# Cache pages written to every fourth partition instead of 32 neighbouring ones, with blocks of keys picked out by strided views

## The chip, the core and the metric

The program runs on one core of a Trainium2 chip. The core has a matrix engine (TensorE, PE in the profile; its weight loads are PEld), a vector engine (DVE), a scalar engine (ACT), GpSimd (POOL) and a sync engine (SP), which here only issues transfers from device memory (HBM) to the on-chip memory (SBUF). SBUF has 128 partitions; the output of matmuls goes to PSUM, eight banks. The metric is device time in microseconds, lower is better; the kernel before took 1801.51 us (median of 3 runs, 1799.30 to 1806.93).

## The reference, cut to what matters

One layer of a decoder: norm and modulation, an input projection, an HGRN2 recurrence beside block-sparse attention (MoBA), a gated merge and output projection, then a mixture of 32 experts. It serves 512 prompt tokens and 8 sample sequences of 8 tokens. The change touches only the attention of the 8 sample sequences over their cached past:

```python
# 8 sequences, 8 heads, 8 new tokens each; past of 2048 = 16 pages of 128 keys; a block is 2 pages (256 keys)
blk_score = jnp.einsum('nhtd,nbhd->nhtb', qf, blk_mean)      # q . mean of each of the 8 blocks
_, idx = lax.top_k(blk_score, k_sel)                         # 3 best blocks per query
phys = page_table[..., logical]                              # pages lie anywhere in the pool
ks = cache_k[phys, hi]; vs = cache_v[phys, hi]               # (n, h, t, 3 * 256, d)
scores.append(jnp.einsum('nhtd,nhtkd->nhtk', qf, ks))
p = jax.nn.softmax(jnp.concatenate(scores, axis=-1), axis=-1)
```

A page of the cache is (8 heads, 128 keys, 64 numbers) of float32: 256 KB of keys and as much of values. All of it is read: 8 sequences x 16 pages x 2 x 256 KB = 67 MB.

## The kernel before, in words

All engines run a program written out by hand, with semaphores between them. A ring of four slots of 2 MB in SBUF takes, one after the other, the weights of the modulation, of the input projection, then the cache, then more weights. The cache phases stand in `SAMPLE_PHASES`: keys of pair 0, keys 1, values 0, keys 2, values 1, keys 3, values 2, values 3, where a pair is two sequences. A phase has four loads (c = 0 to 3), each 2 MB: four pages of each of the two sequences. 32 loads make 256 transfers of 256 KB. The first four loads (32 transfers) are issued long before, near 262 us; the other 28 loads follow from 543 us on.

SP issues them in `load_pages` (L342 to L353). For each sequence of the pair it reads four page numbers from SBUF into registers (L349), and then issues four transfers (L353), one page each. A transfer has a page number in a register, so the source address is known only at run time. A slot's partition holds, for each sequence and head, four consecutive keys of a page (4 x 64 numbers, 1 KB in one run); 32 partitions hold a page. Page q of the four goes to the 32 partitions from 32q on, and the order of issue is q = 0, 2, 1, 3. SP waits for `used[slot]` before it fills a slot again: in a key phase PE gives it after the last transpose of the load, in a value phase after the last matmul with it.

For a key load PE turns the keys (`turn_keys`, 32 transposes, L1099) into four PSUM banks, ACT (L727) and DVE (L1664) copy them to SBUF, PE multiplies them with the queries (`score`, 64 matmuls, L1124) and ACT copies the scores into `S` (`take_scores`, L737), summing each block as it goes. Between the copies of a load, ACT does the score copies of the load before. Column x of a tile of `S` belongs to partition x of the slot; so a block (two pages) is a run of 64 columns there, for each of the four keys r of a partition. DVE then chooses blocks (`choose_blocks`, L1598 to L1632: maxima by block at L1606 and L1608, ranks, a bias that puts refused blocks to zero), ACT takes the exponentials block by block (`exps`, L746), and DVE normalizes. In a value phase PE turns the probabilities (L1152), ACT and DVE copy them to `PT` (L773, L1677), and PE multiplies them with the values (L1167), whose partitions have the same order.

After the pages SP loads the two branch projections (L399) and the gate columns of the input projection (L396); the gates' matmuls (L1196) begin with the third of these four loads.

Of the kernel before, what the change touches and what calls it, by code (L numbers as in the profile page):

```python
# [17 lines left out]
ALU = mybir.AluOpType  # L18
ACT = mybir.ActivationFunctionType
AX = mybir.AxisListType.X  # L20


P = 128
# [51 lines left out]
def part(t, at, *dims):  # L75

    n = 1
    for d in dims:
        n *= d
    v = t[:, at:at + n]  # L80
    if len(dims) == 1:
        return v
    names = "abcde"[:len(dims)]
    return v.rearrange("p (" + " ".join(names) + ") -> p " + " ".join(names), **dict(zip(names, dims)))


def bass_hybrid_step(nc, x_prompt, x_sample, c_prompt, c_sample, cache_k, cache_v, state_hgrn, page_table,
# [6 lines left out]
    with ExitStack() as ctx:  # L94
        def sb(name, cols, dt=F32):
            return ctx.enter_context(nc.sbuf_tensor(name, [P, cols], dt))

        def sem(name):
            return ctx.enter_context(nc.semaphore(name))

        ps = [ctx.enter_context(nc.psum_tensor(f"bank{i}", [P, 512], F32)) for i in range(8)]


        arena = sb("arena", 6 * CHUNK + 4608 + 5120 + 17408)
        ringA = 0
        SC = 4 * CHUNK
# [46 lines left out]
        S = [part(arena, SC + a, 4, 4, P) for a in (4608, 2048)]  # L153
# [46 lines left out]
        sm = sb("sm", 40)  # L200
# [21 lines left out]
        fill = [sem(f"slot{s}_filled") for s in range(6)]  # L222
# [68 lines left out]
        sbias, ssum, soff, bm8, rank8 = (blk[:, a:a + 9] for a in (0, 9, 18, 36, 45))  # L291
# [1 line left out]
        bs8 = mx[:, 32:40]  # L293
        nm1, m1_ = (blk[:, a:a + 1] for a in (54, 55))
        rs1 = blk[:, 56:57]
        bmr = sm[:, 8:40]
        gt8, eq8 = (part(arena, SC + 7808 + a, 8, 8) for a in (0, 64))
        ybuf = [part(arena, 2 * D * t, 2 * D) for t in range(NT)]
        fgain = part(arena, 2 * D * NT, D)
# [42 lines left out]
        def load_pages(eng, what):  # L342

            kind, p, c = what
            slot, cache = where[what][0], cache_k if kind == "k" else cache_v
            dst = ring[slot].rearrange("p (n h c) -> p n h c", n=2, h=BH)
            for n in range(2):
                j = (2 * p + n) * 16 + 4 * c
                _ins, pgs = nc.values_load_multi_w_load_instructions(  # L349
                    pages[0:1, j:j + 4], engines=[mybir.EngineType.SP], min_val=0, max_val=cache.shape[1] - 1)  # L350
                for q in (0, 2, 1, 3):
                    src = cache[0, bass.ds(pgs[q], 1)].rearrange("o h (i r) d -> i (o h) (r d)", r=4)
                    eng.dma_start(dst[32 * q:32 * q + 32, n], src).then_inc(fill[slot], 16)  # L353

        block = ctx.enter_context(nc.Block())

        def rows(t):
            return P if t < PT_ else NSMP
# [240 lines left out]
        def _(act):  # L599
# [89 lines left out]
            for t in range(NT):  # L689
                act.wait_ge(oat_mm, t + 1)  # L690
                r = rows(t)
                act.activation(oaT[:, :, t * P:t * P + r], ps[t % 2][:, 0:4 * r].rearrange("p (k t) -> p k t", t=r),
                               ACT.Copy).then_inc(oat_r, 1)
            for u in range(2 * NT):
                x, t = (qT, kT)[u // NT], u % NT
                r = rows(t)
                act.wait_ge(qkt_mm, u + 1)
                cols = slice(t * P, t * P + r)
                src = ps[2 + u % 2][:, 0:4 * r].rearrange("p (k t) -> p k t", t=r)
# [6 lines left out]
            for u in range(PT_ * BH):  # L706
                i = u // BH
# [19 lines left out]
                    act.activation(keyT[n][hp], ps[hp][:, :], ACT.Copy).then_inc(keyA, 1)  # L727

            def block_of(p, b):
                return S[p % 2][:, b // 2, :, 64 * (b % 2):64 * (b % 2) + 64]  # L730

            def take_scores(p, c):
                act.wait_ge(qks, 4 * p + c + 1)
                for k in range(2):
                    for a in range(2):
                        at = 8 * a + 2 * c + k
                        act.activation(S[p % 2][:, c, a::2, 64 * k:64 * k + 64],  # L737
                                       ps[4 + 2 * a + c % 2][:, 0:256].rearrange("p (r b x) -> p b r x", r=2, b=2)[:, k], ACT.Copy,
                                       accum_out=bs16[p % 2][:, at:at + 1])
                    act.drain().then_inc(ss_ev, 1)  # L740

# [57 lines left out]
            for t in range(NT):  # L799
                act.wait_ge(x2_r, t + 1)  # L800
                square(res, t)
                r = rows(t)
# [564 lines left out]
        def _(v):  # L1367
            TT, TSC, STT, CP = v.tensor_tensor, v.tensor_scalar, v.scalar_tensor_tensor, v.tensor_copy
            RED = v.tensor_reduce
# [35 lines left out]
            for c in range(12):  # L1405
                slot, _f, n = where[("ada", c)]
# [81 lines left out]
            for x in range(AH * NL):  # L1488
# [5 lines left out]
                h, n = x // NL, LEVELS[x % NL]  # L1494
# [23 lines left out]
            for h in range(AH):  # L1518
# [10 lines left out]
                for k in range(2):  # L1529
                    x = st1[h % 2][:, 4 * k:4 * k + 4, :]  # L1530
# [11 lines left out]
            for t in range(NT):  # L1542
                for h in range(AH):
                    r, cols = rows(t), slice(h * P, (h + 1) * P)
# [6 lines left out]
            for s_ in range(NU + 3):  # L1551
                if s_ < NU:
                    i = s_ // BH
# [7 lines left out]
                if 1 <= s_ <= NU:  # L1561
# [4 lines left out]
                    n = (u // BH + 1) * P  # L1566
                    CP(probT[u % 2][:, 0:n], ps[2 + u % 2][:, 0:n]).then_inc(pt_r, 1)
                if s_ >= 2 and (s_ - 2) % BH == BH - 1:
                    i = (s_ - 2) // BH
# [13 lines left out]
            for half in range(2):  # L1583
                for h in range(BH):
                    src, dst = slice(64 * (h % 2), 64 * (h % 2) + 64), slice(64 * half, 64 * half + 64)
# [13 lines left out]
            def choose_blocks(p, step):  # L1599

                sn, bs = snew[p % 2], bs8
                if step == 0:
                    v.wait_ge(ss_ev, NBLK * (p + 1))
                    RED(nm1, sn, AX, ALU.max)
                    TT(bs8, bs16[p % 2][:, 0:8], bs16[p % 2][:, 8:16], ALU.add)
                    RED(bmr, S[p % 2].rearrange("p c r (b x) -> p (c r b) x", b=2), AX, ALU.max)  # L1606
                    v.drain()
                    RED(bm8[:, 0:8].rearrange("p (c b) -> p c b", b=2), bmr.rearrange("p (c r b) -> p c b r", r=4, b=2), AX, ALU.max)  # L1608
                    v.drain()
                if step == 1:  # L1610
                    bj = bs.unsqueeze(1).to_broadcast([P, 8, 8])
                    bi = bs.unsqueeze(2).to_broadcast([P, 8, 8])
                    TT(gt8, bj, bi, ALU.is_gt)
                    TT(eq8, bj, bi, ALU.is_equal)
                    v.drain()
                    TT(eq8, eq8, C["tie"].rearrange("p (i j) -> p i j", j=8), ALU.mult)
                    v.drain()
                    TT(gt8, gt8, eq8, ALU.add)
                    v.drain()
                    RED(rank8[:, 0:8], gt8, AX, ALU.add)  # L1620
                    v.drain()
                    TSC(soff[:, 0:8], rank8[:, 0:8], float(TOPK), -BIG, ALU.is_ge, ALU.mult)
                    v.drain()
                    TT(bm8[:, 0:8], bm8[:, 0:8], soff[:, 0:8], ALU.add)
                    v.drain()
                    RED(m1_, bm8[:, 0:8], AX, ALU.max)
                    v.drain()
                    TT(m1_, m1_, nm1, ALU.max)
                    v.drain()
                    TSC(sbias[:, 8:9], m1_, -0.125, None, ALU.mult)  # L1630
                    v.drain()
                    TSC(sbias[:, 0:8], soff[:, 0:8], sbias[:, 8:9], None, ALU.add).then_inc(sb_r, 1)  # L1632
# [18 lines left out]
            for kind, p in SAMPLE_PHASES:  # L1651
                if kind == "k":
                    for c in range(4):
                        s_ = 4 * p + c
                        for n in range(2):
                            for hp in (2, 3):
                                if n and hp == 3:
                                    slot, _f, u = where[("k", p, c)]
# [13 lines left out]
                else:  # L1672
# [5 lines left out]
                    if p == 2:  # L1678
                        for step in range(2):
                            choose_blocks(3, step)  # L1680
                        norm_probs(3)
# [9 lines left out]
            for m in range(KD):  # L1691
                v.wait_ge(g_r, m + 1)
                v.wait_ge(pr_mm, m + 1)
                for k in range(2):
                    x = sig[2 * (m % 2) + k]
# [24 lines left out]
            for t in range(NT):  # L1720
                r = rows(t)
# [136 lines left out]
            for c in range(2 * NT):  # L1858
                k, t = c // NT, c % NT
# [172 lines left out]
```

## Time and profile before

| what | us |
|---|---|
| median of 3 runs | 1801.51 |
| profiled execution, its own time | 1806.49 |
| span of that execution in the trace | 1804.7 |
| PE busy in it | 1557.8 (86%) |
| ACT, DVE busy in it | 365.1, 486.1 |
| pages loaded and used, in the trace | 543 to 804 |

The page of the profile gives, for the whole span, busy times and, in 40 slices of 45 us, the busy share of each engine, the granted clock of TensorE, the busy share of the 16 DMA engines and what they moved. A view by stretches (windows) gives the same for any stretch. A view of waits says which engine stood for which. The DMA share can pass 1.0, since packets overlap on an engine.

### The profile page before, as it was taken

The numbers are of one execution on the slowest core, as the hardware profiler recorded it, in microseconds if no ns is written. First come the engines' busy times: TensorE is split into PE (matmuls) and PEld (weight loads), VectorE is DVE, ScalarE is ACT, GpSimd is POOL, SyncE is SP. The second block draws the span as 40 slices with busy tenths as digits, with TensorE's granted clock in tenths as the row PEclk, the third lists the DMA queues.
The fourth block names the chain that finished last, engine by engine and source line by source line (L and its number), as shares of the span: only waits on it lengthen the run. The fifth ranks groups of instructions, "written<-read, shape, count | busy, mean of one in ns | idle before, by whom it ended". The sixth has DMA issues, their size and how long they took to land.

```text
span 1804.7 us, 38427 instructions
## 1 busy us (share of the span) xinstructions
PE 1557.8 (86%) x15605; PEld 958.4 (53%) x15605; DVE 486.1 (27%) x1079; ACT 365.1 (20%) x905; POOL 266.6 (15%) x356
## 2 busy tenths in 40 slices
PE   6999999987778576549999898599999999999990
PEld 1257455555556454326777546455555555555550
DVE  0110466554575143300111123411111111111115
ACT  2021223422435242300000103111111111111113
POOL 0000122551120000010000000022222222222220
PEclk9999999996899797869999996599999999999995
DMA  9941212232029999992010208079999999999944
GB/s 320 334 168 47 94 40 54 47 71 76 6 45 217 241 263 239 237 303 66 33 61 1 93 0 314 21 282 364 380 363 359 365 367 376 378 375 379 372 176 169
DMA packets 198160, 365.30 MB, mean 202 GB/s; under 512 B 13691, under 2 KB 79469, under 8 KB 197494
## 3 DMA queue, kind: packets, MB, share of 16 engines
q1 hardware_dynamic: 184774, 340.05, 58.8%
q0 software_dynamic: 13296, 24.05, 4.7%
q8 instruction: 57, 0.93, 0.2%
q14 instruction: 33, 0.27, 0.1%
HBM read 358.51 MB, written 22.41 MB: 211 GB/s over the span
## 4 chain that ended last, share of the span: by engine, by line
PE 73%; SPq 11%; DMA 5%; issue 4%; DVE 4%; DVEq 1%; ACT 1%; POOL 0%; ACTq 0%; POOLq 0%; PEldq 0%
PE bank L1314 19%; PE bank L1337 10%; PE bank L933 10%; SPq L353 7%; PE bank L1196 6%; PE bank L897 4%; PE bank L1246 4%; PE bank L930 3%; PE bank L1213 3%; SPq L349 3%; PE bank L1323 2%; PE bank L957 2%; DMA arena<-in_w_in_dram 1%; PE bank L1296 1%; PE bank L1259 1%
## 5 line engine op out<-in xcount | busy, mean ns | idle before, releaser
L1314 PE MATMUL bank<-arena 128*32 128x256 f32 x6336 | 356.6, 381 | 1.5 <-DVE arena L1898 0.8
L1314 PEld LDWEIGHTS bank<-arena 128*32 128x32 f32 x6336 | 203.4, 110 | 138.4 <-issue 9.4
L1337 PE MATMUL bank<-arena 128*32 128x256 f32 x3168 | 184.6, 381 | 0.0
L933 PE MATMUL bank<-arena 128*128 128x512 f32 (+1 forms) x400 | 176.4, 595 | 0.3 <-PE bank L930 0.3
L1907 DVE COPY arena<-bank 128x256 f32<-128x256 f32 x99 | 42.1, 425 | 415.8 <-PE bank L1314 415.8
L566 POOL DMA_INDIRECT y_rows<-arena,cur_s x99 | 98.1, 991 | 273.7 <-ACT arena L833 175.0
L1196 PE MATMUL bank<-arena 128*128 128x288 f32 x512 | 128.3, 412 | 11.2 <-DMA arena<-in_w_in_dram 11.2
L1337 PEld LDWEIGHTS bank<-arena 128*32 128x32 f32 x3168 | 96.0, 110 | 66.1 <-issue 5.5
L1196 PEld LDWEIGHTS bank<-arena 128*128 128x128 f32 x512 | 98.7, 193 | 39.3 <-issue 8.3
L933 PEld LDWEIGHTS bank<-arena 128*128 128x128 f32 (+1 forms) x400 | 69.9, 179 | 89.8 <-issue 89.1
L827 ACT ACTIVATE arena<-bank 128x128 f32<-128x128 f32 x99 | 27.4, 277 | 350.3 <-PE bank L1323 350.2
L897 PE MATMUL bank<-arena 128*9 128x512 f32 x192 | 87.9, 613 | 10.7 <-DMA arena<-in_w_ada_dram 10.7
L1167 PE MATMUL bank<-arena 128*32 128x256 f32 x512 | 46.1, 523 | 58.5 <-DMA arena<-in_cache_v_dram 58.5
L1099 PE MATMUL bank<-cst,arena 128*128 128x128 f32 x512 | 66.0, 292 | 19.1 <-DMA arena<-in_cache_k_dram 13.2
L1099 PEld LDWEIGHTS bank<-cst,arena 128*128 128x128 f32 x512 | 62.0, 151 | 25.3 <-DMA arena<-in_cache_k_dram 15.1
L477 POOL TENSOR_TENSOR arena<-arena 128x512 f32<-128x512 f32 (+1 forms) x28 | 43.7, 1563 | 193.6 <-ACT arena L643 192.3
L1246 PE MATMUL bank<-arena 128*128 128x512 f32 (+1 forms) x160 | 69.1, 593 | 1.5 <-DMA arena<-in_w_out_dram 1.5
L833 ACT ACTIVATE arena<-bank 128x256 f32<-128x256 f32 x99 | 38.1, 385 | 144.8 <-PE bank L1337 144.8
L1167 PEld LDWEIGHTS bank<-arena 128*32 128x32 f32 x512 | 21.4, 142 | 80.5 <-issue 77.0
L1213 PE MATMUL bank<-arena 128*128 128x288 f32 x256 | 63.5, 407 | 0.6 <-PE bank L1196 0.6
L930 PE MATMUL bank<-arena 128*128 128x288 f32 x256 | 62.6, 407 | 1.2 <-DVE arena L1402 0.9
L1697 DVE TENSOR_TENSOR arena<-arena,bank 128x288 f32<-128x288 f32 x32 | 12.4, 449 | 184.7 <-PE bank L1213 184.7
(322 smaller groups left out, 1698.3 us busy)
## 6 DMA issues: line engine op xcount, KB each, us to landing
arena<-in_w_gate_dram SPq DMA_DIRECT2D x33, 2048.0 KB, 12.5
arena<-in_w_up_dram SPq DMA_DIRECT2D x33, 2048.0 KB, 18.1
arena<-in_w_down_dram SPq DMA_DIRECT2D x33, 2048.0 KB, 17.9
arena<-in_cache_k_dram SPq DMA_DIRECT2D x128, 256.0 KB, 7.3
arena<-in_cache_v_dram SPq DMA_DIRECT2D x128, 256.0 KB, 7.7
arena<-in_w_ada_dram SPq DMA_DIRECT2D x12, 2048.0 KB, 10.3
arena<-in_w_in_dram SPq DMA_DIRECT2D x11, 2048.0 KB, 7.9
out_dram<-arena POOLq DMA_DIRECT2D x8, 512.0 KB, 3.4
```

The lines of the kernel that those rows point to most:

```text
L353: eng.dma_start(dst[32 * q:32 * q + 32, n], src).then_inc(fill[slot], 16)
L566: g.indirect_dma_start(out=y_quarters, in_=yj[par][q], in_offset=None, out_offset=bass.IndirectOffsetOnAxis(ap=cur_s[par][:, q:q + 1], axi ...
L897: ins = MM(ps[6 + n % 2][0:NCOND, :], cT[:, k * NCOND:(k + 1) * NCOND], w[:, k, :], start=(k == 0), stop=(k == KD - 1))
L930: ins = MM(ps[in_bank[u]][:, 0:T // 2], w[:, k, m * P:(m + 1) * P], hT[:, k, cols], start=(k == 0), stop=(k == KD - 1))
L933: ins = MM(ps[in_bank[u]][0:rows(v), :], hT[:, k, v * P:v * P + rows(v)], w[:, k, :], start=(k == 0), stop=(k == KD - 1))
L1099: ins = TR(ps[hp][:, (2 * o + r) * P:(2 * o + r + 1) * P], keys[:, n, 2 * hp + o, P * r:P * r + P], ident)
L1167: ins = MM(ps[6 + n][r0:r0 + 32, 256 * (e % 2):256 * (e % 2) + 256], PT[:, c, n * BH + h].rearrange("p r t -> p (r t)"), vals[:, n, h, :], ...
L1196: ins = MM(bank, w[:, k, (m % 4) * P:(m % 4 + 1) * P], hT[:, k, cols], start=(k == 0), stop=(k == KD - 1))
L1213: ins = MM(bank, w[:, k, m * P:(m + 1) * P], x[:, k, cols], start=(k == 0), stop=(k == 3))
L1246: ins = MM(ps[banks[u % 4]][0:r, :], merged[:, k, t * P:t * P + r], w[:, k, :], start=(k == 0), stop=(k == KD - 1))
L1314: ins = MM(ps[2 + q % 2][ROWS * m:ROWS * m + ROWS, 0:256], xgT[par][:, k, ROWS * q:ROWS * q + ROWS], w[:, k, 256 * (m % 2):256 * (m % 2) + ...
L1337: ins = MM(ps[6 + q % 2][ROWS * m:ROWS * m + ROWS, 0:256], hid[q][:, c, ROWS * half:ROWS * half + ROWS], w[:, 2 * half + c, DQ * m:DQ * m ...
```

## The change

A page is now written to partitions q, q + 4, q + 8, ..., q + 124 instead of 32q to 32q + 31, and the four pages are issued in the order 0, 1, 2, 3. Since partition x now belongs to page x mod 4, a block (pages 0 and 1, or 2 and 3) is in `S` every fourth column and its neighbour: pairs of columns with a step of four. The score copies on ACT read PSUM and write `S` through such views, and the exponentials run over them in place; the number of elements is as before. DVE's maxima take three steps instead of two: over every fourth column (64 results, kept in the arena), over the four keys r (16), over the two pages (8).

```diff
-        bmr = sm[:, 8:40]
+        bmr = part(arena, SC + 7936 + 128, 64)
+        bmp = sm[:, 8:24]
...
-                for q in (0, 2, 1, 3):
+                for q in range(4):
                     src = cache[0, bass.ds(pgs[q], 1)].rearrange("o h (i r) d -> i (o h) (r d)", r=4)
-                    eng.dma_start(dst[32 * q:32 * q + 32, n], src).then_inc(fill[slot], 16)
+                    eng.dma_start(dst[q:P:4, n], src).then_inc(fill[slot], 16)
...
             def block_of(p, b):
-                return S[p % 2][:, b // 2, :, 64 * (b % 2):64 * (b % 2) + 64]
+                return S[p % 2][:, b // 2].rearrange("p r (i b g) -> p b r i g", b=2, g=2)[:, b % 2]
...
-                        act.activation(S[p % 2][:, c, a::2, 64 * k:64 * k + 64],
-                                       ps[4 + 2 * a + c % 2][:, 0:256].rearrange("p (r b x) -> p b r x", r=2, b=2)[:, k], ACT.Copy,
+                        act.activation(S[p % 2][:, c, a::2].rearrange("p r (i b g) -> p b r i g", b=2, g=2)[:, k],
+                                       ps[4 + 2 * a + c % 2][:, 0:256].rearrange("p (r i b g) -> p b r i g", r=2, b=2, g=2)[:, k],
+                                       ACT.Copy,
                                        accum_out=bs16[p % 2][:, at:at + 1])
...
-                    RED(bmr, S[p % 2].rearrange("p c r (b x) -> p (c r b) x", b=2), AX, ALU.max)
+                    RED(bmr.rearrange("p (y g) -> p y g", g=4), S[p % 2].rearrange("p c r (i g) -> p (c r) g i", g=4), AX, ALU.max)
                     v.drain()
-                    RED(bm8[:, 0:8].rearrange("p (c b) -> p c b", b=2), bmr.rearrange("p (c r b) -> p c b r", r=4, b=2), AX, ALU.max)
+                    RED(bmp.rearrange("p (c g) -> p c g", g=4), bmr.rearrange("p (c r g) -> p c g r", r=4, g=4), AX, ALU.max)
+                    v.drain()
+                    RED(bm8[:, 0:8], bmp.rearrange("p (b g) -> p b g", g=2), AX, ALU.max)
                     v.drain()
```

On DVE the step stands between the key copies of a phase's first load (L1664 before, L1668 after) and those of its second. Before, for pair 0 (`blk` and `sm` are small tiles; `bm8` lies in `blk`, `bmr` in `sm`):

```order
L1664 COPY arena<-bank 128x512 x4
L1604 TENSOR_REDUCE blk<-arena 128x1
L1605 TENSOR_TENSOR mx<-mx 128x8
L1606 TENSOR_REDUCE sm<-arena 128x32
L1608 TENSOR_REDUCE blk<-sm 128x8
L1664 COPY arena<-bank 128x512 x4
```

And the same place after, where `bmr` lies in the arena and `bmp` in `sm`:

```order
L1668 COPY arena<-bank 128x512 x4
L1606 TENSOR_REDUCE blk<-arena 128x1
L1607 TENSOR_TENSOR mx<-mx 128x8
L1608 TENSOR_REDUCE arena<-arena 128x64
L1610 TENSOR_REDUCE sm<-arena 128x16
L1612 TENSOR_REDUCE blk<-sm 128x8
L1668 COPY arena<-bank 128x512 x4
```

The copies on either side stay where they were, with one small reduction more between them; nothing else changes its place on any engine, and no wait on a semaphore is added or taken away.

## Rows read from the trace of the kernel before

**Rows 1.** The page, 40 slices of 45 us: DMA's busy tenths, and GB/s.

```profile
DMA  9941212232029999992010208079999999999944
GB/s 320 334 168 47 94 40 54 47 71 76 6 45 217 241 263 239 237 303 66 33 61 1 93 0 314 21 282 364 380 363 359 365 367 376 378 375 379 372 176 169
```

**Rows 2.** Waits from 543 to 804 us: total us, times, longest us.

```profile
PE bank L1167 <- DMA arena<-in_cache_v_dram: 58.5, 12, 7.3
...
PEld bank L1099 <- DMA arena<-in_cache_k_dram: 15.1, 5, 4.5
PE bank L1099 <- DMA arena<-in_cache_k_dram: 13.2, 5, 4.4
```

**Rows 3.** Windows: engines' busy us; the last three columns PEclk, DMA share, GB/s.

```profile
545.00:600.00 55.00, 42.45 (x777) 34.72 (x760) 26.61 (x51) 30.48 (x110) 0.27 (x1) 1.00 1.11 229
...
640.00:650.00 10.00, 8.35 (x121) 7.09 (x119) 7.63 (x21) 6.30 (x24) 0.00 (x0) 1.00 1.11 306
...
700.00:750.00 50.00, 29.75 (x539) 23.62 (x537) 23.94 (x58) 24.22 (x85) 0.00 (x0) 0.93 1.13 237
750.00:795.00 45.00, 21.26 (x273) 11.90 (x273) 3.00 (x5) 1.83 (x4) 0.00 (x0) 0.69 1.11 243
795.00:815.00 20.00, 9.85 (x132) 7.10 (x133) 0.92 (x2) 1.88 (x2) 8.79 (x13) 0.50 1.04 397
1400.00:1440.00 40.00, 40.00 (x696) 23.48 (x691) 5.39 (x14) 5.57 (x16) 11.17 (x15) 1.00 1.01 364
```

**Rows 4.** Timeline of SP, first three batches from 543 us: start, us, instruction.

```profile
544.90 1.82 SPq L353 DMA_DIRECT2D arena<-in_cache_k_dram  x4
...
548.26 1.82 SPq L353 DMA_DIRECT2D arena<-in_cache_k_dram  x4
...
551.65 1.81 SPq L353 DMA_DIRECT2D arena<-in_cache_k_dram  x4
```

**Rows 5.** SP's instructions by line, 540 to 600 us, then L353 whole: ns min/median/max.

```profile
L349 SPq TENSOR_LOAD <-pages x14: 295/299/503, 543.2 to 597.4; - x14
...
L353 SPq DMA_DIRECT2D arena<-in_cache_k_dram x128: 316/317/1668, 262.2 to 712.6; - x128
...
DMA to landing us min/median/max: 3.0/7.4/12.3
```

**Rows 6.** Waits of SP for engines, 543 to 784 us: total us, times, longest.

```profile
SPq L349 <- PE bank L1099: 147.4, 1, 147.4
```

**Rows 7.** Timeline of PE, three pieces: start, us, instructions, idle before and releaser.

```profile
550.62 1.96 PE L1124 MATMUL bank<-arena 64*32 64x256 f32 x64 [0.99 <-ACT arena L727]
552.51 3.71 PE L1099 MATMUL bank<-cst,arena 128*128 128x128 f32 x32
557.22 1.96 PE L1124 MATMUL bank<-arena 64*32 64x256 f32 x64 [0.99 <-ACT arena L727]
...
603.61 3.66 PE L1167 MATMUL bank<-arena 128*32 128x256 f32 x64
...
795.99 3.64 PE L1167 MATMUL bank<-arena 128*32 128x256 f32 x32 [6.56 <-DMA arena<-in_cache_v_dram]
...
813.37 10.51 PE L1196 MATMUL bank<-arena 128*128 128x288 f32 x32 [8.26 <-DMA arena<-in_w_in_dram]
```

**Rows 8.** Groups by line: out<-in, shapes, count, busy us, mean ns, idle before.

```profile
L727 ACT ACTIVATE arena<-bank 128x512 f32<-128x512 f32 x64 | 36.9, 597 | 65.5 <-PE bank L1099 63.7 <-issue 1.7
...
L737 ACT ACTIVATE arena<-bank 128x128 f32<-128x128 f32 x64 | 17.1, 274 | 4.1 <-PE bank L1124 2.3
...
L746 ACT ACTIVATE arena<-arena,blk 128x256 f32<-128x256 f32 x32 | 16.3, 508 | 8.6 <-DVE blk L1632 6.8
...
L1606 DVE TENSOR_REDUCE sm<-arena 128x32 f32<-128x2048 f32 x4 | 9.1, 2279 | 0.0
...
L773 ACT ACTIVATE arena<-bank 128x512 f32<-128x512 f32 x8 | 4.8, 596 | 5.2 <-PE bank L1152 5.2
...
L1608 DVE TENSOR_REDUCE blk<-sm 128x8 f32<-128x32 f32 x4 | 0.7, 186 | 0.3
```

## The prediction, made before the changed kernel ran

> **What bounds the kernel now.** I read the page's slices first. From slice 13 to 18 the DMA engines are busy all the time and yet move only 217 to 303 GB/s, where slices 28 to 38 move 359 to 380 [rows 1]. These slices are the cached pages, and the waits say that this is what PE stands for there: 58.5 us before the matmuls with values and 13.2 before the transposes of keys (15.1 on the weight side, the same stretches) [rows 2]. The windows sharpen it. Pages come at 229 to 243 GB/s with a busy share above 1.1, so the engines are not idle, they are slow. In the 20 us after the last page, with weights in the same queue, the rate is 397, and with experts' weights 364 [rows 3]. Two things differ between a page and a weight transfer: a page goes to 32 neighbouring partitions and not to 128, and its runs are 1 KB and not 2 or 4. The one window that speaks on these two is 640 to 650 us: the same page transfers, with the same 1 KB runs, at 306 GB/s. So the length of a run does not hold the rate at 237; something between the transfers does, and it can let go.
>
> The stage is the 28 loads that follow 543 us: 28 x 2.097 MB = 58.7 MB. The first is issued at 544.9 [rows 4], and PE gets the last value load at 795.99 [rows 7]: 251 us, 234 GB/s.
>
> **What the next bound is.** SP takes its time for the issue too. Batches of four transfers start at 544.90, 548.26 and 551.65, while the queue is still empty and nothing holds SP back: 3.375 us for a batch of 1.049 MB, or 311 GB/s [rows 4]. An issue itself is 317 ns by the median and up to 1668 where the queue pushes back; the rest of a batch is the load of the page numbers (299 ns for the read, and the register work behind it) [rows 5]. The window at 306 GB/s lies just under this pace [rows 3]. So once transfers go faster than 311 GB/s, SP's own program is the bound, and I do not count on more.
>
> **The change part by part.**
>
> *The pages.* A transfer keeps its bytes, its 1 KB runs and its 32 partitions; only their places change, over the whole of SBUF instead of a quarter. What that is worth the trace does not show. Bounds: nothing (237 GB/s stays), and SP's pace (311). I take the second, since the nearest rows on either side of the difference (397 and 364 over 128 partitions, 306 for pages in one window) lie at or above it.
>
> The Trainium skill, page "SBUF — State Buffer", section "Door 1: The DMA port swizzle", says that a transfer's rate goes by how many of 16 ports its partitions reach, that any 32 neighbours reach eight, and gives 218 GB/s as their asymptote; the trace's 229 to 243 agree with it within a tenth. By its map, every fourth partition reaches all 16. So by this rule the ceiling doubles, SP's pace decides and 52 us are gained (below); by the length of the runs alone nothing would be gained. The same section says that transfers to two halves hardly help each other, so by it the order 0, 2, 1, 3 could not cure the crowding; no run here shows that yet.
>
> The sum at SP's pace. A load of 2 MB is two batches, 6.75 us. SP starts at 543.2 [rows 5]; before that it stood 147.4 us for its first slot, and in the whole stage never again [rows 6]. Eight loads fill the rest of the ring's lead: 543.2 + 8 x 6.75 = 597.2. The ninth goes into the slot of the first value load, which PE has to use first. That work does not wait for pages today: its two first loads together run at 603.61 for 3.66 us [rows 7], so the first is done at 605.4. SP now waits there, 597.2 to 605.4: about 8 us, a wait that is not in the trace of before. From 605.4 on there are 20 loads: 135 us, to 740.4. The shortest landing is 3.0 us [rows 5], so the last page is there near 744, against 795.9: **52 us earlier**.
>
> Does PE keep up? A key load takes 6.6 us of PE when its pages are there (550.62 to 557.22 from score to score) [rows 7]: just under 6.75. A value load is half of the 3.66 us, 1.8 at full clock and 3.64 at half [rows 7]. A phase of values thus lasts some 14 us (with 6 for probabilities ahead of it) against 27 of loading, and gives back what a phase of keys loses. Slots come free before SP asks for them from then on: the second to fourth value slots at about 607, 609 and 611, asked for at 612, 619 and 626.
>
> Behind the stage nothing changes in size: two branch weights and the gates' columns follow in the same queue, and PE waits 8.26 us for the third of these [rows 7]. That chain hangs on the end of the pages, in the queue as on PE, so it moves with them. At the granted clock of 0.50 there, the level of 1.2 GHz [rows 3], the first gates take 10.51 us; should the clock be higher, the next weights are late instead, and I count nothing.
>
> *The score copies and exponentials.* 64 score copies of 274 ns and 32 exponentials of 508 [rows 8] get runs of two numbers. No row has such runs. The nearest have runs of eight in a turned order (L773, 596 ns) and cost what plain ones do (L727, 597) [rows 8]: lower bound nothing, and nothing is below it since elements stay the same in number. From 597 against 274 ns an element costs 0.84 ns; if all took double, a copy costs 108 ns more, a load (four copies, between ACT's two pairs of key copies, on the chain to the next score) 0.43 us. Only the eight key loads ahead of 605.4 count, since afterwards value phases have slack: 3.5 us. The exponentials lie in gaps of ACT (65.5 us of idle before its key copies [rows 8]).
>
> *DVE's maxima.* Four times 2279 ns now, reading every fourth number, and one reduction more (186 ns for a like one, with its drain 0.3 us) [rows 8]. Pair 0's alone lies ahead of 605.4; behind it on DVE stand the key copies of the second load, and PE's scores wait for those. Between 0.3 and, read at half pace, 2.6 us.
>
> The Trainium skill speaks against these two: "SBUF — State Buffer", in the note on cachelines under "Door 1", says that SBUF is read in lines of 16 bytes and that each step to a new line costs. DVE now takes one number of each line. It gives no price; no row of before reads so.
>
> Of 0.3 to 6 us I take 2, near the rows without a price. **Sum: 52 - 2 = 50 us.** From the profiled execution's 1806.5 that gives 1756.5; that execution was 5.0 over the median of the runs (1801.5), so I forecast 1751.5, said as **1752**. Own range: 6 us of strided reading instead of none, and a landing of 3 to 7 us under load: 1745 to 1762.
>
> **The rivals.**
>
> *Half way.* Engines still meet at the same places, now and then, and pages come at some 270 GB/s, between 237 and 311. For: the window at 306 came and went within the same stage without any change [rows 3]. Then 58.7 MB take 217 us against 251, a gain of 34, less the 2 for the views, give or take 2: 1768 to 1772. Chance 0.09.
>
> *No effect.* The rate hangs on the 1 KB runs, whose reading from HBM is the slow side. For: only pages have them. Against: 306 GB/s in rows 3. The stage stays load-bound and hides the dearer views: 1800 to 1804. Chance 0.06.
>
> *Slower: the strided views become the bound.* The place is ACT's four score copies within a key load. Without the loads' limit the gain is 52 us; 16 key loads with 52/16 = 3.2 us more each eat it, 0.8 us a copy, so it decides from copies of some 1.1 us, four times today's. At five times (1.37 us) a load has 4.4 more: 70 - 52 = 18 slower, 1820. Against: turned copies cost nothing today. DVE's reductions alone can't do it: four times 2.3 us at a fivefold price are 37 us more in all, under the 52. (The Trainium skill's note on cachelines, named above, is the rule that would have it so, with no price.) Chance 0.04.
>
> **How the numbers follow.** Forecast 0.81, half way 0.09, no effect 0.06, slower 0.04. About 0.5% (9 us) is what a measurement here can tell from no change: faster 0.90, same 0.06, slower 0.04. The range takes the forecast's own, 3 us below it for the clock of PE and most of the half-way case: 1741 to 1772.
>
> **What would show it.** In the page stage, windows near 300 to 311 GB/s instead of 237; issues at 317 ns nearly everywhere; SP waiting once, near 597 to 605, for PE's value matmuls; PE's waits for values down from 58.5 us to a small rest; the last value matmul near 745 to 750; L737 and L746 near 274 and 508 ns. Wrong it is if pages stay under 250 GB/s, if SP waits for slots again and again (then PE or ACT set the pace), or if the stage ends early and the gates' weights come as late as before.

## The result, and the profile after

The changed kernel took 1827.81 us (median of 4 runs, 1825.75 to 1829.32) against 1800.50 for the kernel before in the same comparison: a ratio of 1.0144, interval 1.0117 to 1.0171. I had forecast 1752. The change is slower by 27 us. Ratios here and below leave out runs in a slower state: one of before (1976 us), two of before without its range check (1807.28 and 1807.83), and one of the last kernel of this document (6482 us, for which no run gives a cause). The profiled execution of after took 1828.73, with a span of 1826.6 against 1804.7.

The pages' stretch, slices 13 to 18 of the page, looks like nothing happened if only GB/s is read. The tenths above it tell the story [rows 1].

```profile
DMA  9941211122027777784020206169999999999954
GB/s 321 326 166 47 92 46 47 46 70 75 6 52 221 222 229 231 227 274 137 1 92 1 92 0 258 70 218 367 379 364 366 355 377 369 379 372 379 375 184 167
```

The windows of after, with the columns of [rows 3]:

```profile
545.00:600.00 55.00, 43.56 (x810) 36.29 (x809) 29.84 (x54) 31.57 (x112) 3.50 (x7) 0.99 0.69 214
640.00:650.00 10.00, 7.45 (x155) 6.04 (x161) 8.22 (x15) 3.54 (x12) 0.00 (x0) 1.00 0.68 212
700.00:750.00 50.00, 34.48 (x572) 28.24 (x565) 21.96 (x42) 21.30 (x70) 0.00 (x0) 0.85 0.71 227
750.00:795.00 45.00, 22.21 (x297) 12.39 (x289) 10.57 (x25) 7.16 (x22) 0.00 (x0) 0.64 0.74 234
```

The engines move about the same bytes per second at a busy share of 0.71 instead of 1.13. Before, they were busy and slow; now they are idle for three tenths of the time or more. They are starved, and the starver is SP. Its first two batches of four transfers (start, us, instructions), to be held against [rows 4]:

```profile
547.88 2.98 SPq L354 DMA_DIRECT2D arena<-in_cache_k_dram  x4
552.41 3.95 SPq L354 DMA_DIRECT2D arena<-in_cache_k_dram  x4
```

A batch starts 4.53 us after the one ahead of it, not 3.375: 1.049 MB in 4.53 us is 231 GB/s, which is the rate in the windows. The pages' line, whole program, in ns min/median/max, answers to [rows 5]:

```profile
L354 SPq DMA_DIRECT2D arena<-in_cache_k_dram x128: 602/602/1597, 263.4 to 732.4; - x128
L354 SPq DMA_DIRECT2D arena<-in_cache_v_dram x128: 602/602/1662, 585.8 to 806.3; - x128
...
DMA to landing us min/median/max: 2.8/3.3/8.2
```

One issue takes 602 ns, where it took 317. Its minimum is its median, so this is not a queue that pushes back; it is the price of the instruction. Four of them are 1.14 us more, and the batch is 1.155 us longer. A transfer lands 3.3 us after its issue instead of 7.4: no transfer waits for another. The chain of work that sets the end says the same for 600 to 700 us:

```profile
by line: SPq L354 60.1%; SPq L350 20.5%; issue 20.0%
```

L354 is the issue, L350 the page numbers. In that stretch the chain holds nothing but SP's own program. The waits for pages from 543 to 840 us (total us, times, longest) are a little longer than in [rows 2]:

```profile
PE bank L1169 <- DMA arena<-in_cache_v_dram: 63.4, 12, 7.8
...
PE bank L1198 <- DMA arena<-in_w_in_dram: 21.7, 1, 21.7
...
PE bank L1101 <- DMA arena<-in_cache_k_dram: 16.1, 7, 5.0
```

The one for the gates' weights (in_w_in) has nearly doubled. Before it read:

```profile
PE bank L1196 <- DMA arena<-in_w_in_dram: 11.2, 2, 8.3
```

SP itself never waits for a slot once it has begun [rows 6]; its only other wait from 400 to 900 us is for the gates' weights, behind the pages:

```profile
SPq L350 <- PE bank L1101: 146.8, 1, 146.8
SPq L397 <- PE bank L1169: 5.3, 1, 5.3
```

PE's timeline at the end of the pages [rows 7] (start, us, instructions, idle before and releaser):

```profile
810.30 3.64 PE L1169 MATMUL bank<-arena 128*32 128x256 f32 x32 [6.18 <-DMA arena<-in_cache_v_dram]
...
839.17 18.49 PE L1198 MATMUL bank<-arena 128*128 128x288 f32 x64 [21.68 <-DMA arena<-in_w_in_dram]
```

**Where 22 us of span went.** From one profiled execution to the other: the page stage (PE's first transposes of keys) starts 3.2 us later, at 540.3 instead of 537.1; from there to the last value matmul it is 258.9 us before and 270.0 after, 11.1 more; from that matmul to the end of the gates 8.6 more; the rest is 1 us shorter. The 3.2 lie ahead of all pages that the stage loads, and runs differ there by as much without the change: in the runs below, this start lies at 537.1 to 539.9 for neighbours with SP alone, and at 538.0 to 540.6 for every fourth partition. (The medians differ by 27 because the profiled execution of before was 6 us above its own median.)

The 8.6 have their row in SP's timeline. Before:

```profile
785.17 0.99 SPq L399 DMA_DIRECT2D arena<-in_w_proj_a_dram  x1
...
789.49 115.66 SPq L396 DMA_DIRECT2D arena<-in_w_in_dram  x4
```

and after:

```profile
806.99 0.60 SPq L400 DMA_DIRECT2D arena<-in_w_proj_a_dram  x1
...
808.18 119.81 SPq L397 DMA_DIRECT2D arena<-in_w_in_dram  x4
```

Before, the landings were so far behind SP that the first branch weights were issued 10.8 us ahead of the last value matmul (785.17 against 795.99). Now it is 3.3 us (806.99 against 810.30). Behind the last value matmul POOL loads the prompt's inputs again, before and after:

```profile
805.70 2.20 POOL L528 DMA_DIRECT2D arena<-in_x_prompt_dram  x4 [260.42 <-DVEq L1649]
```

```profile
818.07 2.20 POOL L529 DMA_DIRECT2D arena<-in_x_prompt_dram  x4 [269.58 <-DVEq L1653]
```

This reload begins 16.2 us behind SP's first issue of gates' weights before, and 9.9 us after. So more of these weights is still on its way when the reload starts, and shares the DMA engines with it.

The two lines of dearer reading, in ns [rows 8]: DVE's maxima went from 2279 to 3938, ACT's score copies from 274 to 286.

```profile
L1608 DVE TENSOR_REDUCE arena<-arena x4: 3777/3938/3997, 573.7 to 750.2; 128x64 f32<-128x2048 f32 x4
```

```profile
L738 ACT ACTIVATE arena<-bank x64: 274/286/299, 550.8 to 744.7; 128x128 f32<-128x128 f32 x64
```

### The profile page after: what moved, and what is told of

The parts are those of the page before. It is cut to its first block, busy times and chain, and to the rows that moved or that the text cites. A ratio compares the mean times of both kernels' runs of the same rounds, so it can differ in the third digit from the quotient of the medians.

```text
span 1826.6 us, 38435 instructions
## 1 busy us (share of the span) xinstructions
PE 1562.3 (86%) x15605; PEld 961.2 (53%) x15605; DVE 493.2 (27%) x1083; ACT 366.4 (20%) x905; POOL 266.7 (15%) x356
## 4 chain that ended last, share of the span: by engine, by line
PE 73%; SPq 12%; issue 4%; DMA 4%; DVE 4%; DVEq 1%; ACT 1%; POOL 0%; ACTq 0%; POOLq 0%; PEldq 0%
PE bank L1316 19%; PE bank L1339 10%; PE bank L935 10%; SPq L354 8%; PE bank L1198 7%; PE bank L899 4%; PE bank L1248 4%; PE bank L932 3%; PE bank L1215 3%; SPq L350 3%; PE bank L1325 2%; DMA arena<-in_w_in_dram 2%; PE bank L959 2%; PE bank L1298 1%; PE bank L1261 1%
## 5 line engine op out<-in xcount | busy, mean ns | idle before, releaser
L1198 PE MATMUL bank<-arena 128*128 128x288 f32 x512 | 128.3, 412 | 21.7 <-DMA arena<-in_w_in_dram 21.7
```

The costliest lines, as they stand in the source:

```text
L1198: ins = MM(bank, w[:, k, (m % 4) * P:(m % 4 + 1) * P], hT[:, k, cols], start=(k == 0), stop=(k == KD - 1))
```

## The experiments

The theory after the result: the places do cure the crowding, but a transfer to partitions with a step costs SP 602 ns to issue, and SP's pace, now 231 GB/s, is the bound. The rivals: the strided views slow the stage; the long reach itself makes transfers slow; the stage's loss comes from the order of the pages. All ratios are to the kernel before, run beside it on the same chip; its median there was 1800.2 to 1808.9 us, so a few us between medians of different comparisons say nothing.

**The views alone.** Pages stay where they were; only the reading changes, so the blocks are mixed from the pages of two.

```diff
 # load_pages as before; take_scores, block_of and the maxima as after
-                    RED(bmr, S[p % 2].rearrange("p c r (b x) -> p (c r b) x", b=2), AX, ALU.max)
+                    RED(bmr.rearrange("p (y g) -> p y g", g=4), S[p % 2].rearrange("p c r (i g) -> p (c r) g i", g=4), AX, ALU.max)
```

> Pages go to 32 neighbouring partitions in the order 0, 2, 1, 3 as before; the views of the blocks are those of the changed kernel, so the blocks it forms are mixed from pages of two blocks (that part of the result is left wrong). Theory issue: the loss sits in SP, whose issue of a page rose from 317 to 602 ns, so here the issue is 317 again, pages come at 230 to 243 GB/s, the maxima take 3.9 us as in the changed kernel but off the path, and the time is that of before within 5 us (1796 to 1806). Theory views: the slower maxima (2.28 to 3.94 us) and what waits behind them cost the 27 us, so the time is 1820 to 1830 here too.

Measured: 1806.60 us, ratio 1.0029 (0.9987 to 1.0070); pages at 231 to 253 GB/s at a share of 1.10 to 1.13, and the issue as before:

```profile
L354 SPq DMA_DIRECT2D arena<-in_cache_k_dram x128: 316/317/1678, 262.2 to 716.6; - x128
```

The dearer maxima cost nothing that can be measured, and the interval ends below that of the change. The rival of strided views as the cause of the 27 us is out.

**The places alone.** The views stay as before, so here too the blocks are mixed.

```diff
-                for q in (0, 2, 1, 3):
+                for q in range(4):
-                    eng.dma_start(dst[32 * q:32 * q + 32, n], src).then_inc(fill[slot], 16)
+                    eng.dma_start(dst[q:P:4, n], src).then_inc(fill[slot], 16)
```

> Pages go to every fourth partition, order 0 to 3, as in the changed kernel; the views of the blocks are those of before, so the blocks are mixed here too (that part of the result is left wrong). Theory issue: issue 602 ns, a batch of four 4.5 us, pages at 225 to 235 GB/s, landing in 3.3 us, the time 1820 to 1830. Theory views: 1798 to 1806, since the maxima are back at 2.28 us.

Measured: 1825.81 us, ratio 1.0137 (1.0069 to 1.0206), the whole of the loss.

```profile
L353 SPq DMA_DIRECT2D arena<-in_cache_k_dram x128: 602/602/1410, 263.3 to 731.8; - x128
...
DMA to landing us min/median/max: 2.7/3.3/7.2
```

**A shorter batch.** For each page number SP checks that it lies in range (the L350 register work behind the read). After, with this check left out, has the same issues and a shorter batch.

```diff
                     pages[0:1, j:j + 4], engines=[mybir.EngineType.SP], min_val=0, max_val=cache.shape[1] - 1,
+                    skip_runtime_bounds_check_because="page_table is a permutation of the pool's pages")
```

> The changed kernel, with SP's range check of the page numbers left out of the program (the numbers are valid): four register operations of 147 ns and what stands between them, about 1.0 us of each batch of four, go. Theory issue: SP's pace is the bound, so a batch falls from 4.5 to about 3.5 us, pages come at about 300 GB/s, the stage ends some 50 us earlier and the time is 1765 to 1785. Rival transfers: the transfers themselves are slow at these places, the pace stays at 231 GB/s, issues stretch over 602 ns, and the time stays at 1820 to 1830.

Measured: 1771.66 us, ratio 0.9836 (0.9770 to 0.9903). Two batches, and a window:

```profile
546.16 2.96 SPq L355 DMA_DIRECT2D arena<-in_cache_k_dram  x4
549.62 2.96 SPq L355 DMA_DIRECT2D arena<-in_cache_k_dram  x4
```

```profile
640.00:650.00 10.00, 7.95 (x192) 6.42 (x192) 3.29 (x7) 8.83 (x32) 0.00 (x0) 1.00 0.91 296
```

A batch is 3.46 us (303 GB/s), and the pages follow to 276 to 296 GB/s. Nothing about a transfer was changed, only what SP does between them; the rate went up by a quarter and the time fell by 56 us against after. So SP's pace is the bound, and the long reach of a transfer is not. And now SP does wait for a slot once, 1.8 us near 605, for PE's value matmuls.

**The same on before.**

> The kernel before, with the same range check left out. Theory: there the transfers are the bound (four per 4.4 us, 237 GB/s) and not SP, so SP only waits longer at its queue: pages at 230 to 245 GB/s, time 1796 to 1806, that of before. Rival: SP's program is the bound before the change too, and the time falls by 20 us or more.

Measured: 1799.18 us by the median of ten runs (1778.87 to 1807.83), ratio 0.9956 (0.9911 to 1.0002): no clear change. Issues are stretched (492 and 656 ns by the median, 316 at the least): the queue is full and pushes back. The windows:

```profile
545.00:600.00 55.00, 43.91 (x805) 35.86 (x803) 26.40 (x53) 31.03 (x111) 3.09 (x6) 1.00 1.10 235
650.00:700.00 50.00, 33.12 (x460) 24.89 (x459) 10.51 (x18) 15.28 (x48) 0.00 (x0) 0.73 1.12 281
700.00:750.00 50.00, 37.65 (x652) 28.38 (x650) 25.19 (x58) 25.08 (x87) 0.00 (x0) 0.86 1.11 298
```

Neighbours are bound by the DMA engines, not by SP. In this execution, the second shortest of the ten (1786.98 us), the crowding let go from 650 us on, as it did for 10 us in [rows 3]. Why it lets go stays open.

**Step or reach.** Before, with a page on every second partition of one half.

```diff
-                    eng.dma_start(dst[32 * q:32 * q + 32, n], src).then_inc(fill[slot], 16)
+                    eng.dma_start(dst[64 * (q // 2) + q % 2:64 * (q // 2) + 64:2, n], src).then_inc(fill[slot], 16)
```

> The kernel before with a page on every second partition of one half of SBUF (pages 0 and 1 interleaved on partitions 0 to 63, pages 2 and 3 on 64 to 127), in the order 0, 2, 1, 3. A block is then still 64 columns in a row, so the views of before stay and the result is whole. Theory step: SP pays for any partition step over one, so the issue is near 602 ns, a batch 4.5 us, and the time 1818 to 1832. Theory span: SP pays for a transfer that reaches over the whole of SBUF, so the issue stays at 317 ns, and the time is that of before or a little less (1790 to 1806), landings near 7 us. Either way the transfers should not get faster (landing of 3.3 us) unless it is the step itself, and not the reach over all partitions, that ended the crowding.

Measured: 1828.49 us, ratio 1.0168 (1.0114 to 1.0222).

```profile
L353 SPq DMA_DIRECT2D arena<-in_cache_k_dram x128: 596/596/1584, 263.0 to 731.6; - x128
```

```profile
700.00:750.00 50.00, 34.36 (x554) 28.62 (x547) 18.79 (x39) 20.52 (x69) 0.00 (x0) 0.84 0.98 227
```

A step of two costs 596 ns, nearly what a step of four does. As far as two steps show, the price is that of a step at all, not of the distance. And the engines are busier again for the same bytes (0.98 at 227 GB/s, against 0.71), and a page lands after 4.4 us by the median. How these places would do with a quicker issue was not run. Behind the pages PE waits 13.7 us for the gates' weights in this run, with a lead of SP of 4.2 us and a reload 12.7 us behind their first issue: the lead by itself does not set this wait.

**The order alone.** Before, with its pages in the order 0, 1, 2, 3.

```diff
-                for q in (0, 2, 1, 3):
+                for q in range(4):
```

> The kernel before with the four pages of a batch issued in the order 0, 1, 2, 3, and nothing else. Theory places: transfers crowd where neighbours of one half of SBUF are written, so two transfers in a row to one half crowd more than halves in turn: pages at 210 to 225 GB/s instead of 237, time 1810 to 1830. Rival: the order does nothing, 1796 to 1806.

Measured: 1814.20 us, ratio 1.0102 (1.0048 to 1.0156). By the medians the order matters for neighbours, by about 1%. The trace bears this out in part: 217 GB/s in the first window, against 229 in [rows 3].

```profile
545.00:600.00 55.00, 43.36 (x800) 35.56 (x800) 24.84 (x46) 29.56 (x104) 2.36 (x5) 1.00 1.09 217
```

From 650 us on it is quicker than before (249 to 264 GB/s against 237 to 243), and from 545 to 795 us the two are level, 241 and 243; but this execution is the shortest of its four (1806.47). In after the order was not varied. That the order makes the loss is out all the same: the step of two keeps the order 0, 2, 1, 3 and loses as much as the change.

**The tail.** After, with POOL's reload held back until the second of the gates' loads has landed.

```diff
+            g.wait_ge(fill[where[("in", 9)][0]], where[("in", 9)][1])
```

> The changed kernel; POOL reads the tokens and the router's weights again only when the second pair of gate weights has landed (they are needed some 200 us later). Theory lead: of the 27 us about 9 to 11 arise behind the page stage. SP has no lead on the queue any more, so the three loads behind the pages are under way while POOL's reload shares the DMA engines with them, and PE waits 21.7 us where it waited 8.3 and then 2.9. Without the overlap the gates begin 10 to 13 us earlier: 1812 to 1819. Rival: these loads are late by the queue alone and the reload does not touch them: 1824 to 1830.

Measured: 1817.96 us, ratio 1.0110 (1.0064 to 1.0156). PE's wait for the gates' weights falls from 21.7 to

```profile
PE bank L1199 <- DMA arena<-in_w_in_dram: 10.2, 1, 10.2
```

That is near the 11.2 of before, and 10 us of the 27 by the medians. The intervals of this run and of after overlap by a little; the same edit was therefore made twice more below.

**A second issuer.** After without the check, and POOL issues the pages of each pair's second sequence.

```diff
-                    load_pages(sp, what)
+                    load_pages(sp, what, (0, 1) if what[:2] == ("k", 0) else (0,))
...
+            for what, slot, f, n in loads:
+                if what[0] in ("k", "v") and what[:2] != ("k", 0):
+                    g.wait_ge(used[slot], n)
+                    load_pages(g, what, (1,), mybir.EngineType.Pool)
```

> The changed kernel without SP's range check, and with half of the pages (the second sequence of each pair) issued by POOL, from the second pair of sequences on and for all values but not for the first four loads; the slots have a second semaphore for these. Theory issue: with SP's share of a load at 3.5 us instead of 7, pages come as fast as the transfers go, above 311 GB/s in the windows that wait for pages, and the stage ends near 740 to 748: time 1745 to 1762. Rival: POOL's own way of issuing is no faster than SP's or its transfers crowd with SP's, pages stay under 300 GB/s: 1768 or more.

Measured: 1757.31 us, ratio 0.9768 (0.9726 to 0.9811).

```profile
L361 POOL DMA_DIRECT2D arena<-in_cache_v_dram x64: 580/580/589, 574.1 to 722.6; - x64
```

```profile
545.00:600.00 55.00, 43.59 (x812) 36.32 (x809) 29.99 (x55) 31.81 (x112) 22.43 (x39) 1.00 0.93 297
640.00:650.00 10.00, 6.59 (x152) 5.37 (x136) 4.71 (x10) 8.64 (x34) 3.30 (x6) 1.00 1.08 347
700.00:750.00 50.00, 29.37 (x578) 21.65 (x562) 15.36 (x34) 14.56 (x45) 15.78 (x28) 0.82 0.93 323
```

With two issuers the pages come at 297 to 347 GB/s, and now it is SP that waits for slots again and again: 182 us in 13 waits instead of 147 in one, and 23 more for value slots.

**Before, with a slow SP.** Pages stay on neighbours; ahead of each transfer SP does eleven waits that are long fulfilled. (The edit also changes one constant table, and with it values of the samples; PE, DVE, ACT and POOL have as many instructions as before, and SP has five more for each of these transfers in the trace.)

```diff
+                    if (kind, p) != ("k", 0):
+                        for _ in range(11):
+                            eng.wait_ge(lvl_in, 48)
                     eng.dma_start(dst[32 * q:32 * q + 32, n], src).then_inc(fill[slot], 16)
```

> The kernel before (32 neighbours, order 0, 2, 1, 3, its own views), with waits that are long fulfilled ahead of each page transfer on SP, about five short instructions or 0.3 us, from the fifth load on: SP's pace is brought to that of the changed kernel and nothing else is changed. Theory issue: a batch takes 4.5 to 4.9 us, SP and no longer the transfers set the pace, pages come at 215 to 232 GB/s, and the time is that of the changed kernel or above (1818 to 1845), without any strided place or view. Rival: transfers hide SP's longer program as they hid the range check in the run without it: 1796 to 1806.

Measured: 1833.53 us, ratio 1.0139 (1.0093 to 1.0184). The issue itself stays at 317 ns, the batch is 4.70:

```profile
545.41 2.81 SPq L356 DMA_DIRECT2D arena<-in_cache_k_dram  x4
550.11 4.20 SPq L356 DMA_DIRECT2D arena<-in_cache_k_dram  x4
```

```profile
700.00:750.00 50.00, 30.89 (x512) 25.07 (x520) 16.56 (x33) 17.06 (x55) 0.00 (x0) 0.86 0.87 219
```

and PE's wait for the gates' weights is 21.3 us, as after. A slow SP alone makes both parts of the loss. It also corrects my reading of two rows. At this pace, somewhat slower than that of after, neighbours show a share of 0.87, so of the fall from 1.13 to 0.71 the slower pace made a part and the places the rest. And a page lands after 3.7 to 3.9 us by the median, so the fall from 7.4 to 3.3 is for the most part the pace too.

**A second issuer on before.** The edits of the second issuer, on neighbours.

> The kernel before without SP's range check and with half of the pages issued by POOL, as in the fastest run so far, but to 32 neighbouring partitions. Theory: both are needed. With neighbours the transfers crowd and stay near 237 to 250 GB/s (share of the DMA engines over 1.0, landing above 10 us), so the time is 1785 to 1810. Rival: the second issuer alone gives the gain, and the places none: 1750 to 1765.

Measured: 1813.54 us, ratio 1.0025 (0.9994 to 1.0057); before had 1808.85 here.

```profile
700.00:750.00 50.00, 32.27 (x488) 26.26 (x496) 16.60 (x33) 17.06 (x55) 10.46 (x19) 0.81 1.08 234
```

A quicker issue without the places buys nothing: 234 GB/s at 1.08, and a transfer lands after 11.0 us by the median.

**The tail, twice more.** After without the check, with the late reload:

> The changed kernel without SP's range check, and with POOL's reload after the second pair of gate weights. Expected from the two alone (1771.7 without the check; 10 us by the later reload): 1759 to 1766. If the reload no longer matters once pages come faster, 1768 to 1774.

Measured: 1761.11 us, ratio 0.9748 (0.9702 to 0.9794); wait for the gates' weights 9.7 us instead of 20.2. And with POOL as second issuer too:

> The changed kernel without SP's range check, half of the pages issued by POOL, and POOL's reload after the second pair of gate weights: the version that should beat both kernels. Its page stage ends as without the later reload; behind it PE waited 20.0 us for the gate weights, of which some 10 should go: 1743 to 1752. If the rest of the wait is the loads' own queue alone: 1755 to 1759.

Measured: 1747.84 us by the median of six runs, ratio 0.9664 (0.9625 to 0.9703), the fastest version here and faster than both kernels.

```profile
740.40 0.63 PE L1194 MATMUL bank<-arena 64*8 64x64 f32 x32
...
754.23 18.14 PE L1215 MATMUL bank<-arena 128*128 128x288 f32 x64 [10.26 <-DMA arena<-in_w_in_dram]
```

The last value matmul is over near 740.4, where before it began at 795.99. The late reload took 9.9, 10.6 and 9.5 us off the medians of the three kernels it was put into, each against a run of another comparison; within the traces PE's wait falls by 11.5, 10.5 and 9.7 us (from 21.7, 20.2 and 20.0). It was not tried on before.

Ratios to the kernel before:

| | neighbours | every fourth |
|---|---|---|
| SP alone | 1 | 1.0144 |
| SP alone, no range check | 0.9956 | 0.9836 |
| SP and POOL, no range check | 1.0025 | 0.9768 |

Down the left column the DMA engines hold the pages, down the right one the issue does. The change moves the kernel from left to right in the one row where that is a loss.

## Why the prediction was wrong

*Pages are slow since transfers to the same 32 neighbours crowd each other.* Right: with two issuers every fourth partition takes 297 to 347 GB/s, neighbours 224 to 249. Where SP sets the pace the share is 0.87 for neighbours (219 GB/s) and 0.71 for every fourth (227). What makes them crowd the runs do not show. The Trainium skill ("SBUF — State Buffer", "Door 1: The DMA port swizzle") has ports behind this: 32 neighbours reach half of the ports, and so would every second partition of one half, while every fourth of all reaches them all. The shares at SP's pace agree: 0.87 and 0.98 for the first two, 0.71 for the third. Its 218 GB/s for half of the ports does not bind this stream, which goes to both halves: the prediction found 229 to 243 within a tenth (243 is 11% above it), but [rows 3] have 306 from 640 to 650 us, and before without the check has 298. Its remark that two halves hardly help each other stands on the same page under "Can I just issue two DMAs to hit both halves?"; the order, which changed the time of before by 1% (1.0048 to 1.0156), does not speak against it.

*"So once transfers go faster than 311 GB/s, SP's own program is the bound."* The bound was right, its size was wrong, and this is the step that failed. 311 GB/s came from batches of 3.375 us, and those contain four issues of 317 ns that went to neighbours [rows 4, 5]. I listed what a transfer keeps (bytes, runs, number of partitions) and what it changes (places), and took the issue's price along without asking whether it hangs on the places. It does: 602 ns. With it a batch takes 4.53 us, and my own sum reads 28 loads of two such batches, 254 us, where SP measured 259 (547.88 to 806.99); I had reckoned with 3.375, or 189. The bounds failed with it: I set them at "nothing (237 GB/s stays), and SP's pace (311)", so that no loss was inside. The issue of a strided transfer was an operation that the trace of before did not show, and it needed a bound of its own, below nothing too: with 263 ns more an issue a batch takes 4.43 us and 311 GB/s have become 237; from there on the change loses, and 285 is what came.

Where SP's pace is put back near what I had counted on, the time comes near the forecast: after without the check has batches of 3.46 us and took 1771.66, and with the late reload, which takes away the tail's surprise, 1761.11. That is 9 over the forecast, of which 56 batches at 0.085 us are 5.

*SP would wait for a slot near 597 to 605.* It did not; SP was too slow to catch up with PE. Without the check it did, once, but for 1.8 us instead of 8; with two issuers it waits 12 times more.

*"That chain hangs on the end of the pages, in the queue as on PE, so it moves with them."* Wrong by 9 to 10 us. I took the queue's lead over PE for a constant. It was a product of the crowding: SP had issued all pages 10.8 us before the last value matmul began. Where SP sets the pace this lead is one landing, 3.3 us, and what is queued behind the pages starts late and meets POOL's reload. My last sign of a wrong forecast ("the gates' weights come as late as before") looked in that direction, without a price.

*The views at 2 us.* No run contradicts it, but the size cannot be told: the views alone came to -2 to +13 us (0.9987 to 1.0070). Their parts are 0.05 us a load for ACT (12 ns a copy), 31 ns more for each of 32 exponentials (539 instead of 508), and for DVE 1.66 us a maximum (3938 - 2279) and 0.25 for its small steps (264 and 170 ns instead of 186). The Trainium skill's note on cachelines under "Door 1: The DMA port swizzle", that each step to a new line of 16 bytes costs, agrees with the trace: a reduction that takes one number of each line took 1.73 times as long. It also writes 64 results instead of 32, and no run parts the two. The rival that went by it named the right sign and the wrong engine: the slower side came, by SP's issue, not by ACT's copies.

## What to carry to other kernels

Before a transfer is given a new shape, price its issue as well as its flight: where many small transfers leave one queue, bytes of a batch over the time of a batch at the issuer is a bound of its own, and a price taken from the old shape needs a bound on the dear side. Read the DMA share beside the GB/s: nearly the same rate (237 and 227) at 1.13 and at 0.71 are two different limits, and each asks for the other half of the cure. When a producer loses its lead, look at what is queued behind it.

## What was not expected of the hardware

- SP's issue of a page to 32 neighbouring partitions took 317 ns, to every second 596, to every fourth 602; why the step costs is open. POOL's took 580 (every fourth) and 583 (neighbours), so for POOL the step cost nothing here.
- The range check of four page numbers costs SP 1.07 us a batch (4.53 against 3.46), more than an issue.
- The crowding of transfers to neighbours can let go within a run, from 235 to 298 GB/s at nearly the same share (1.10 and 1.11). The runs of before spread from 1788 to 1814 us (19 runs on one chip), those of after from 1825.75 to 1829.32 (four); that the spread comes from the crowding is not shown.
- Eleven waits that are already fulfilled (five instructions in the trace) took SP about 0.33 us (2.81 against 1.82 us for a batch from its first issue on, three gaps).
